# Reordering the front end of a decoder-layer kernel: the order of gate, query and value products

## What was changed

TensorE: four of the eight product steps of value tile 3 go ahead of the turned ranks (before: two, behind them); vs4 goes ahead of gg; qs ahead of the turned decays; qg behind vs7; vg ahead of the turn of qg and the own keys; the groups of ks are dealt anew among the tiles of y. ScalarE and VectorE have their lists in a matching order: the value tile 2 and the second half of gg's split go ahead of the gates, the squares of the memory tiles ahead of the decayed keys, the SiLU of gg (with its two table loads) behind the first two earlier tiles. Banks are dealt anew in GROUPS, and the buffers of vs count as free ahead of those of qg. The DMA queue issues the first two earlier tiles ahead of the pieces from 13 on (the second of qg, and vg). w_kg lies in memory as eight blocks of 128 x 272, one per load, in place of one array of 128 x 8 x 272.

```diff
@@ -78,7 +78,7 @@
 
 def released(p):
 
-    return (FIRST["vg"] - 1, 1, p) if p < FIRST["vs"] + 4 else (p, 0, p)
+    return (FIRST["qg"] - 1, 1, p) if p < FIRST["vs"] + 4 else (p, 0, p)
 
 
 def slots(n, extensions, only):
@@ -127,9 +127,9 @@
 
 GROUPS = [(f"kg{_t}", (7, 6, 0, 1, 2, 3, 4, 5)[_t]) for _t in range(TT)]
 GROUPS += [("vs0", 7), ("vs1", 6), ("vs2", 0), ("lrT0", 4), ("lrT1", 5), ("rT", 2),
-           ("gate00", 1), ("gate01", 4), ("gate10", 5), ("gate11", 7), ("vs3", 6), ("gg", 2), ("vs4", 0), ("vs5", 7),
-           ("kT0", 0), ("kT1", 1), ("kT2", 3), ("kT3", 4), ("qs", 5), ("vs6", 6), ("qg", 2), ("vs7", 7),
-           ("qsT", 5), ("qgT", 2), ("vg", 0), ("y0", 4), ("y1", 5), ("y2", 7), ("y3", 6)]
+           ("vs3", 6), ("gate00", 1), ("gate01", 4), ("gate10", 5), ("gate11", 7), ("vs4", 0), ("gg", 2), ("vs5", 7),
+           ("qs", 5), ("kT0", 0), ("kT1", 1), ("kT2", 3), ("kT3", 4), ("vs6", 6), ("vs7", 7), ("qg", 3),
+           ("qsT", 5), ("vg", 0), ("qgT", 3), ("y0", 4), ("y1", 5), ("y2", 7), ("y3", 6)]
 for _g in range(8):
     GROUPS.append((f"ks{_g}", (2, 3, 0, 4, 2, 3, 0, 1)[_g]))
     if _g == 2:
@@ -427,7 +427,7 @@
                     if n == 0:
                         if k == 0:
                             sp.dma_start(wcols[:], io["wcols"]).then_inc(wcols_landed, 16)
-                        sp.dma_start(kgraw[:, k, :], io["w_kg"][:, k, :]).then_inc(kgw_landed[k], 16)
+                        sp.dma_start(kgraw[:, k, :], io["w_kg"][k]).then_inc(kgw_landed[k], 16)
             sp.dma_start(wgu[:], io["w_gk_up3"]).then_inc(wgu_landed, 16)
             pieces(FIRST["vs"], FIRST["vs"] + 4)
             for t in range(TT):
@@ -435,9 +435,9 @@
             pieces(FIRST["gg"], 13)
             for t in range(2):
                 tile(TT + t, io["mem_n"][t])
-            pieces(13, FIRST["ks"])
             for t in range(2):
                 earlier_tile(t)
+            pieces(13, FIRST["ks"])
             pieces(FIRST["ks"], FIRST["ks"] + 4)
             for t in range(2, TT - 1):
                 earlier_tile(t)
@@ -608,25 +608,25 @@
             value_products(0)
             value_products(1)
             value_products(2)
+            value_products(3, range(0, 4))
             ranks_turned()
             norms_turned()
-            value_products(3, range(0, 2))
+            value_products(3, range(4, KT))
             gates()
-            value_products(3, range(2, KT))
+            value_products(4)
             own("gg", "gg")
-            value_products(4)
             value_products(5)
+            own("qs", "qs")
             decays_turned()
-            own("qs", "qs")
             value_products(6)
+            value_products(7)
             own("qg", "qg", 4, 256)
-            value_products(7)
             wait_evacuated(pe, "qs")
             transposes("qsT", [qtok[:, j * P:(j + 1) * P] for j in range(4)])
+            own("vg", "vg", last_use=False)
             wait_evacuated(pe, "qg")
             pe.wait_ge(own_keys, 1)
             transposes("qgT", [qtok[:, 512 + j * P:512 + (j + 1) * P] for j in range(2)] + [kgt[:, 0, j * P:(j + 1) * P] for j in range(2)])
-            own("vg", "vg", last_use=False)
 
             def key_group(g, ks_=range(KT)):
                 f, hf = g // 2, g % 2
@@ -647,9 +647,11 @@
 
             for t in range(TT - 1):
                 if t in (2, 4):
-                    key_group(0, range(0, 5) if t == 2 else range(5, KT))
+                    key_group(0, range(0, 6) if t == 2 else range(6, KT))
                 if t in (4, 6):
-                    key_group(1, range(0, 3) if t == 4 else range(3, KT))
+                    key_group(1, range(0, 5) if t == 4 else range(5, KT))
+                if t == 6:
+                    key_group(2, range(0, 4))
                 pe.wait_ge(xt_hi, t + 1)
                 pe.wait_ge(xt_lo, t + 1)
                 wait_evacuated(pe, f"kT{t // 2}")
@@ -663,7 +665,8 @@
                         ins.then_inc(full(y), 1)
                 if t < TT - 2:
                     ins.then_inc(xn_used, 1)
-            key_group(2)
+            key_group(2, range(4, KT))
+            key_group(3, range(0, 4))
             wait_bank(pe, "S")
             for k in range(KT):
                 if k % 2 == 0:
@@ -720,7 +723,7 @@
 
 
             for g in range(3, 8):
-                for k in range(KT):
+                for k in range(4 if g == 3 else 0, KT):
                     key_group(g, [k])
                     if g == 4 and k in (4, 5, 6, 7):
                         gla_scores(2 * (k - 4), 2 * (k - 4) + 2)
@@ -978,6 +981,8 @@
             for hf in range(2):
                 wait_full(act, f"lrT{hf}")
                 act.activation(lrt[:, hf * HALF:(hf + 1) * HALF], bank(f"lrT{hf}")[0:3 * RANK, :], ACT.Copy).then_inc(freed(f"lrT{hf}"), 1)
+            value_tile(2)
+            high("gg", 2)
             for f in range(2):
                 for hf in range(2):
                     g = f"gate{f}{hf}"
@@ -995,13 +1000,11 @@
             st.mark(act.activation(gt[:], pre[:], ACT.Abs))
             st.settle()
             st.mark(act.activation(gt[:], gt[:], ACT.Exp, scale=-1.0))
-            high("gg", 2)
+            value_tile(3)
             st.settle()
             act.activation(gt[:], gt[:], ACT.Ln, bias=1.0).then_inc(log_ready, 1)
             act.wait_ge(row_written, 16)
             act.dma_start(rb[:], rstd_row.rearrange("t p -> (t p)").unsqueeze(0).to_broadcast([P, SEQ])).then_inc(rb_landed, 16)
-            value_tile(2)
-            value_tile(3)
             high("qs", 0, 2)
             act.wait_ge(sums_ready, 1)
             act.activation(gt[:, :, 0:PRIOR], gt[:, :, 0:PRIOR], ACT.Exp, scale=1.0 / 16).then_inc(decay_ready, 1)
@@ -1009,34 +1012,35 @@
             high("qs", 2)
             value_tile(5)
 
+            squares(TT, TT + 2)
             for t in range(TT - 1):
                 act.wait_ge(kt_made, t + 1)
                 act.activation(ktokhi[:, t, :], kgt[:, t + 1, :], ACT.Identity).then_inc(kt_hi, 1)
-            wait_full(act, "gg")
-            act.activation(gout[:], bank("gg"), ACT.Silu, scale=rstd[:, 0:1]).then_inc(freed("gg"), 1)
-            act.preload_act_table_set("natural_log_exp_and_others")
             high("qg")
             wait_full(act, "qs")
             act.wait_ge(rstd8_ready, 1)
             act.activation(qtok[:, 0:512], bank("qs"), ACT.Identity, scale=rstd8).then_inc(freed("qs"), 1)
+            act.wait_ge(xn_squared, TT + 2)
+            inverse_root(rstd[:, TT:TT + 2], lnv[:, TT:TT + 2], ssq[:, TT:TT + 2], 1.0 / D, rstd_ready)
+            high("vg", 0, 2)
             value_tile(6)
+            high("vg", 2)
+
+            def earlier_high(t):
+
+                act.wait_ge(xn_landed[t % 2], 16 * (4 + t // 2))
+                act.activation(xthi[t % 2][:], xn[t % 2][:], ACT.Identity).then_inc(xt_hi, 1)
+
+            value_tile(7)
             wait_full(act, "qg")
             act.activation(qtok[:, 512:768], bank("qg")[:, 0:256], ACT.Identity, scale=rstd8).then_inc(freed("qg"), 1)
-            squares(TT, TT + 2)
-            act.wait_ge(xn_squared, TT + 2)
-            inverse_root(rstd[:, TT:TT + 2], lnv[:, TT:TT + 2], ssq[:, TT:TT + 2], 1.0 / D, rstd_ready)
-
-            def earlier_high(t):
-
-                act.wait_ge(xn_landed[t % 2], 16 * (4 + t // 2))
-                act.activation(xthi[t % 2][:], xn[t % 2][:], ACT.Identity).then_inc(xt_hi, 1)
-
-            high("vg")
-            value_tile(7)
             wait_full(act, "qsT")
             act.activation(qsT[:].rearrange("p j t -> p (j t)"), bank("qsT"), ACT.Copy).then_inc(freed("qsT"), 1)
             earlier_high(0)
             earlier_high(1)
+            wait_full(act, "gg")
+            act.activation(gout[:], bank("gg"), ACT.Silu, scale=rstd[:, 0:1]).then_inc(freed("gg"), 1)
+            act.preload_act_table_set("natural_log_exp_and_others")
             high("ks")
             wait_full(act, "vg")
             act.activation(vgo[:], bank("vg"), ACT.Identity, scale=rstd[:, 0:1]).then_inc(freed("vg"), 1)
@@ -1363,17 +1367,17 @@
             decayed_low(TT - 2)
             low("qg")
             low("vg")
+
+            def earlier_low(t):
+                dve.wait_ge(xt_hi, t + 1)
+                dve.tensor_tensor(xtlo[t % 2][:], xn[t % 2][:], xthi[t % 2][:].bitcast(F32), ALU.subtract).then_inc(xt_lo, 1)
+
+
+            earlier_low(0)
+            earlier_low(1)
             wait_full(dve, "qgT")
             dve.tensor_copy(qgT[:].rearrange("p j t -> p (j t)"), bank("qgT")[:, 0:256])
             dve.tensor_copy(kgT[:].rearrange("p j t -> p (j t)"), bank("qgT")[:, 256:512]).then_inc(freed("qgT"), 1)
-
-            def earlier_low(t):
-                dve.wait_ge(xt_hi, t + 1)
-                dve.tensor_tensor(xtlo[t % 2][:], xn[t % 2][:], xthi[t % 2][:].bitcast(F32), ALU.subtract).then_inc(xt_lo, 1)
-
-
-            earlier_low(0)
-            earlier_low(1)
             low("ks")
```

(18 more changed lines are left out.)

## What the kernel has to compute

```python
proj = h @ w_in                      # h = rms_norm(x)
q_g, k_g, v_g, g_g, gk_lr, q_s, k_s, v_s = jnp.split(proj, split_points(), axis=-1)
gk = jax.nn.log_sigmoid(gk_lr @ w_gk_up + b_gk) / 16.0
# GLA:  S_t = diag(exp(gk_t)) S_{t-1} + k_t^T v_t ;  o_t = q_t S_t
o_g = rms_norm(gla_chunked(q_g, k_g, v_g, gk), gla_norm_w) * jax.nn.silu(g_g)
o_s = stick_breaking_attention(heads(q_s), heads(k_s), heads(v_s))
x = x + jnp.concatenate([o_g, o_s], axis=-1) @ w_out
```

## Where the time went without the edit

| | |
|---|---|
| time, median of 3 | 394.38 us (393.5 to 395.52) |
| profiled execution: time, span of the slowest core | 394.25 us, 392.5 us |
| spans of the 8 cores | 389.4 to 392.5 us |
| TensorE busy | 382.4 us (97%) |
| VectorE, ScalarE busy | 266.0 us (68%), 255.3 us (65%) |
| DMA | 84.39 MB, mean 215 GB/s |
| granted TensorE clock | 1.00 of full speed (0.996 on one core) |

### Its profile

The page is one execution under the profiler, slowest core; times in us unless marked ns, Lnnn a source line. Parts: engine busy times, 40 slices in busy tenths (PEclk is TensorE's granted clock), DMA queues, the critical chain, the costliest instruction groups (busy, mean ns, idle before and its releaser), DMA issues.

```text
span 392.5 us, 5694 instructions; the slowest of 8 cores (389.4 to 392.5 us)
## 1 busy us (share of the span) xinstructions
PE 382.4 (97%) x2081; PEld 316.7 (81%) x2081; DVE 266.0 (68%) x331; ACT 255.3 (65%) x403; POOL 2.4 (1%) x15
## 2 busy tenths in 40 slices
PE   8999988999999999999999999999999999999996
PEld 7987866888999898787676777888887888888885
DVE  2657036853932256636999964986478999999863
ACT  4467588586822115046787899797588997776761
POOL 2000000000000000000000000000000000000000
PEclk9999999999999999999999999999999999999999
DMA  7995946663833222048953315999999999999901
GB/s 204 293 331 202 277 154 144 231 214 122 256 114 105 103 83 78 2 164 267 301 181 107 109 55 159 298 333 343 329 333 315 337 339 345 311 332 340 326 7 53
DMA packets 24442, 84.39 MB, mean 215 GB/s; under 512 B 2856, under 2 KB 4192, under 8 KB 24288
## 3 DMA queue, kind: packets, MB, share of 16 engines
q1 hardware_dynamic: 24256, 83.51, 64.9%
q10 hardware_dynamic: 160, 0.53, 0.8%
HBM read 83.50 MB, written 0.53 MB: 214 GB/s over the span
## 4 chain that ended last, share of the span: by engine, by line
PE 82%; DMA 6%; SPq 5%; ACT 4%; issue 1%; DVE 1%; ACTq 0%; DVEq 0%
PE ps_all L488 24%; PE ps_all L490 23%; PE ps_all L489 23%; DMA xn<-x_n 6%; PE ps_all L523 4%; PE ps_all L742 2%; PE ps_all L769 2%; SPq L430 2%; SPq L426 1%; ACT whi L938 1%; SPq L405 1%; PE ps_all L871 1%; SPq L414 1%; ACT pre L985 1%; ACT xn L943 1%
## 5 line engine op out<-in xcount | busy, mean ns | idle before, releaser
L1291 DVE TENSOR_TENSOR wlo<-raw,whi 128x1024 fp32r<-128x1024 f32 x128 | 149.9, 1224 | 32.1 <-ACT whi L938 31.9
L938 ACT ACTIVATE whi<-raw 128x1024 fp32r<-128x1024 f32 x124 | 122.3, 1055 | 3.1 <-DMA raw<-weights 3.1
L488 PE MATMUL ps_all<-whi,hTb_hi 128*128 128x512 f32 x104 | 41.0, 394 | 0.0
L490 PE MATMUL ps_all<-wlo,hTb_hi 128*128 128x512 f32 x104 | 40.6, 390 | 0.0
L489 PE MATMUL ps_all<-whi,hTb_lo 128*128 128x512 f32 x104 | 40.5, 389 | 0.0
L488 PE MATMUL ps_all<-whi,xhi 128*128 128x512 f32 (+1 forms) x96 | 37.1, 387 | 2.5 <-DVE wlo L1291 1.8
L489 PE MATMUL ps_all<-whi,xlo 128*128 128x512 f32 (+1 forms) x96 | 36.6, 381 | 0.0
L490 PE MATMUL ps_all<-wlo,xhi 128*128 128x512 f32 (+1 forms) x96 | 36.6, 381 | 0.0
L488 PE MATMUL ps_all<-whi,mhi 128*128 128x512 f32 x64 | 27.2, 425 | 0.0
L488 PE MATMUL ps_all<-xhi,whi 128*128 128x512 f32 x64 | 25.5, 399 | 0.0
L490 PE MATMUL ps_all<-wlo,mhi 128*128 128x512 f32 x64 | 25.1, 392 | 0.0
(11 more groups left out here) (221 smaller groups left out, 738.9 us busy)
## 6 DMA issues: line engine op xcount, KB each, us to landing
raw<-weights SPq DMA_DIRECT2D x128, 512.0 KB, 11.6
xn<-x_n SPq DMA_DIRECT2D x15, 512.0 KB, 5.5
xraw<-x_t SPq DMA_DIRECT2D x7, 512.0 KB, 10.4
kgraw<-w_kg SPq DMA_DIRECT2D x8, 136.0 KB, 10.0
xn<-mem_n SPq DMA_DIRECT2D x2, 512.0 KB, 8.7
mraw<-mem_t SPq DMA_DIRECT2D x1, 1024.0 KB, 5.8
xraw<-x_t SPq DMA_DIRECT2D x2, 256.0 KB, 3.4
rb<-rstd_row ACTq DMA_DIRECT2D x1, 512.0 KB, 6.6
```

The lines of the kernel that those rows point to most:

```text
L488: pe.matmul(dst, s_hi, m_hi, start=first, stop=False, skip_group_check=True)
L490: return pe.matmul(dst, s_hi, m_lo, start=False, stop=last, skip_group_check=True)
L938: act.activation(w_hi_of(p)[:], raw[RAW_SLOT[p][0]][:], ACT.Identity).then_inc(hi_made["act"], 1)
L1291: dve.tensor_tensor(w_lo_of(p)[:], raw[RAW_SLOT[p][0]][:], w_hi_of(p)[:].bitcast(F32), ALU.subtract).then_inc(lo_made["dve"], 1)
```

## Timing with the edit

New time over old: 1.0129, so slower.

The changed kernel is slower: 400.93 us (median of 5 runs) against 394.65 us before, a ratio of 1.0129 with a 95% interval of 1.0103 to 1.0154. The forecast was 391.8 us. One run of the changed kernel (426.13 us, one die at a clock of 0.88 to 0.94) counts in the median but not in the ratio, which compares only runs without such a disturbance.

What follows compares the result with a forecast made beforehand. The prediction took TensorE to bound the kernel before and after (busy 382.4 of 392.5 us). Its sum was 394.4 - 3.5 (waits gone) + 1.2 (new wait in qs) - 0.3 (key blocks) = 391.8 us, range 390.0 to 393.8.

Steps and rivals of the forecast that it cites:

- The later stages pass a gain on, since TensorE holds them.: Stages behind the front end: held by TensorE, they should pass on the summed gain, from 394.4 to 391.8 us.
- An idle time costs its own length.: TensorE's front-end waits: removed idle time counted at about its length, 3.1 us listed, 3.5 us by matmul starts.
- The three waits in the front end go: TensorE ahead of turned ranks (1.0 us), ahead of gates (0.3), inside gg (1.8): all go, giving 3.5 us.
- qs, moved to directly behind vs5, waits for its first low part and gives back 1.2 us.: TensorE at qs: wants VectorE's first low part at 73.1 us, ready at 74.2 us; about 1.2 us given back.
- The key blocks, each now in one piece in memory, gain 0.3 us.: Key products: one-piece blocks touch 0.7 us of waits for kghi; rows stay 1088 bytes long; 0.3 us gain booked.
- The slower way that was named: DMA queue: vg or first earlier tile late for TensorE, 4 to 5 us lost once, 396.5 us; slower given 0.08.

## Looking back

### Why the prediction was wrong

**The cause of the outcome.** The change moved four steps of key group 3 from behind the GLA state product to ahead of it. VectorE and ScalarE need about 8 us from the state product to the inputs of the GLA scores; TensorE had 8.9 us of key products to fill that time and now has 6.1 us. So every core idles 2.0 us at the scores, and most cores lose clock (22 of the 32 of the four runs that the ratio rests on). In the profiled execution seven cores fall to the 1.2 GHz level right there, for 10 to 14 us, which costs 4.4 to 6.4 us more. With these four steps alone put back the kernel took 393.07 us (0.9966 of the kernel before) in place of 400.93 us (1.0129); the kernel before with only the keys dealt anew took 400.77 us (1.0165).

**Point by point.**

- *The later stages pass a gain on, since TensorE holds them.* This step failed. The dealing of the key groups lay in the diff and was described, but the sum had no term for it: the prediction looked for idle time that the change takes away and for a new one in qs, and treated work moved between stages as free because TensorE is busy there. A busy TensorE says nothing of the slack of the chain that runs beside it. In the trace before that slack could be read: the last input of the scores is ready at 155.19 us, the first score starts at 155.93 us. Slack of 0.7 us against 2.7 us of work taken out gives the 2.0 us that the chip shows.
- *An idle time costs its own length.* The sum counted each wait at its own length. That held for none of the cores that lost their clock. Filling the same 2.0 us with matmuls that compute nothing of use, at unchanged dependences, brought the time from 400.93 to 394.31 us, by the ratios to the kernel before from 1.0129 to 0.9999. The idleness, not the delay, made most of the loss (about 5.1 us against 1.2 us). The Trainium skill, "TensorE: Matmul & The Clock Gate", section "What's actually happening", says that the clock follows how busy TensorE has been and that the monitor runs freely, without regard to when the kernel starts; the rows fit this, with full clock in dense work and 0.50 right behind the wait, and with one and the same wait after which seven cores fell and one did not. That the spared core owes its clock to where it stood against the monitor is not shown.
- *The three waits in the front end go (1.0 us ahead of the turned ranks, 0.3 us ahead of the gates, 1.8 us inside gg), for 3.5 us.* Mis-sized: it was 1.8 us. The waits were read on one core, the slowest of the profiled execution. On the other seven, no core had the 1.0 us ahead of the ranks, and none the 0.3 us ahead of the gates; with the same front end and only the keys dealt anew, no core waited over 0.3 us at either. TensorE of core 1, before, has no bracket at either:

```profile
48.31 1.03 PE L583 MATMUL ps_all<-ident,lr 128*48 128x128 f32 x8
50.76 1.20 PE L600 MATMUL ps_all<-lrt,wgu_split 48*128 48x512 f32 x4
60.78 0.47 PE L488 MATMUL ps_all<-whi,xhi 128*128 128x512 f32 x1 [1.78 <-DVE wlo L1291]
```

  From the first value product to the first product of y, seven cores took 69.6 to 69.8 us before and core 0 alone 71.3 us; with the keys dealt as before all eight took 68.3 to 69.0 us. The two waits of core 0 were slack in the others, and the slowest core differs from run to run, so only the wait that all share counts.
- *qs, moved to directly behind vs5, waits for its first low part and gives back 1.2 us.* The mechanism was right, the size less so: 0.5 us on the cores that wait once (on the slowest core TensorE wanted the low part at 73.4 us and had it at 73.9 us; the forecast had 73.1 and 74.2 us). Five of the eight cores wait a second time, for 0.4 to 1.0 us: there the second piece of qs lands late, and all that ScalarE has behind it slips. On core 4 ScalarE waits 5.33 us for that piece, which the forecast took to be there:

```profile
71.96 1.06 ACT L941 ACTIVATE whi<-raw 128x1024 fp32r<-128x1024 f32 x1 [5.33 <-DMA raw<-weights]
```

- *The key blocks, each now in one piece in memory, gain 0.3 us.* Not settled. The first value product starts at 31.4 to 33.8 us over the cores before and at 31.0 to 32.8 us after, but at 30.7 to 34.4 us with the same key blocks and the keys dealt as before. The spread over the cores of one execution is many times the term. This part alone was not tried.
- *The slower way that was named*, vg or the first earlier tile landing late, did not come: no row after shows TensorE waiting for either. The one wait in that stretch, 0.4 us ahead of the last earlier tile on the slowest core, stood there before too (0.6 us on the same core).

With the right terms the front end is worth -1.8 + 0.5 = -1.3 us on a core that waits once in qs, and less on one that waits twice (68.3 to 69.0 us against 69.7 us). The changed kernel with the keys dealt as before was 1.2 us faster than the kernel before (ratio 0.9969, 0.9949 to 0.9989). For the slowest core after, against the like core before: first value product 1.0 us earlier, the same 69.7 us to y (1.2 us of waits in qs and 0.6 us elsewhere, in gaps too short to be listed, use up what the wait in gg gives), then 2.0 us more to the scores (54.1 against 52.1) and 6.0 us more to the end (242.7 against 236.7), together 7.0 us: 399.2 against 392.2 us.

### What to carry to other kernels

For each block of work that a change moves, find the dependent chain on the other engines that this work covers, and compare the chain's end with the start of its consumer in the trace before; a TensorE that is busy throughout hides how little slack there is. An idle time of TensorE behind dense work may cost two to three times its length on top of itself through the clock (4.4 to 6.4 us for 2.0 us here). Where a chain can't be covered, throwaway matmuls in the wait are worth a trial: here they took 394.3 us against 400.9 us. Read a wait on all cores before it enters the sum: one that a single core has gains little, since the next slowest core then sets the time (the two slowest of the kernel before stood at 392.5 and 392.2 us).

### What the runs showed of the hardware

A wait of 1.96 us, the same on all eight cores, was followed by half clock on seven of them and by none on the eighth; over the four runs of the changed kernel one to four cores were spared, and not the same ones. The wait of 1.8 us inside gg, followed at once by products of 512 columns, stands in the execution of the kernel with only the keys dealt anew and on every core of the kernel before, and the clock fell behind none of them.

A wait can also cost the clock with no light matmuls behind it, and the kernel before shows it once. Its core 4 waits 1.85 us in the key products, with dense products of 272 columns behind, and is at half clock for about 3 us:

```profile
11.10 2.12 PE L535 MATMUL ps_all<-kghi,xhi 128*128 128x272 f32 x8 [1.85 <-ACT kghi L958]
```

```profile
core 4: us, PE busy (x) PEld busy (x) DVE busy (x) ACT busy (x) POOL busy (x), PEclk, DMA share, GB/s
10.00:11.00 1.00, 0.00 (x0) 0.00 (x0) 0.02 (x1) 0.43 (x1) 0.00 (x0) 1.00 0.94 314
...
12.00:13.00 1.00, 1.00 (x6) 1.00 (x5) 0.62 (x1) 0.88 (x1) 0.00 (x0) 0.50 0.86 275
```

That is why this core has 0.996 and not 1.00. A wait of 1.87 us at the same place did the same on core 5 of the changed kernel with the keys dealt as before, and one of 1.86 us, 2 us earlier, on core 0 of the kernel with the filled wait did not. So light matmuls of 64 x 32 are not needed for a fall, and with the wait filled they did not bring one about. Behind the 2.0 us wait eight of them come first and more stand between the key products, and there the half clock lasted 10 to 14 us; whether they are what makes it so much longer than behind the key products stays open, since no run varied them apart.
